# Output-projection weights loaded after the residual rows, and their splits placed later

## The edit

Five places change. SyncE issues xr[0], xr[1] and xr[2] ahead of all woB loads. VectorE makes the third piece of woA after the first softmax division (`normal_probs(0)`), and that division comes after `ya_lo_rows(2)`, `ya_lo_rows(3)` and `corner("P4", 3)`. ScalarE makes the high parts of woB in the order 0, 1, 2, 3 with pieces 2 and 3 behind the probabilities of row 1, and the waits of that order are changed to match.

```diff
@@ SyncE
-            for n, t in enumerate(IN_ORDER["P4"]):
-                if n in (1, 3):
-                    i = n // 2
-                    sp.wait_ge(wo_split, 3 + i)
-                    sp.dma_start(xr[i][:], xt[i]).then_inc(x_in[i], 16)
+            for i in range(2):
+                sp.wait_ge(wo_split, 3 + i)
+                sp.dma_start(xr[i][:], xt[i]).then_inc(x_in[i], 16)
+            sp.wait_ge(prod_done, in_at("P3", 3))
+            sp.dma_start(xr[2][:], xt[2]).then_inc(x_in[2], 16)
+            for t in IN_ORDER["P4"]:
                 sp.wait_ge(prod_done, in_at("P4", t))
                 for g in range(KV):
                     row = DA + (g * G + t) * DH
                     sp.dma_start(woB_raw[t][g * DH:(g + 1) * DH, :], w_out[row:row + DH, :]).then_inc(block_in[t], 16)
-            sp.dma_start(xr[2][:], xt[2]).then_inc(x_in[2], 16)
@@ ScalarE
                 if t == 0:
                     act_e.wait_ge(prod_done, in_at("P4", 1))
                 elif t == 2:
-                    act_e.wait_ge(c_out, corner_at("P3", 1))
-                elif t == 3:
                     act_e.wait_ge(ya_gated, 6)
...
             u_gelu(7)
-            woB_piece(2)
             probs_to_sbuf(0, 1)
-            woB_piece(3)
             woB_piece(0)
             yb_to_sbuf(0)
...
             ya_square(7)
             woB_piece(1)
+            woB_piece(2)
 
             for r in range(T):
                 if r + 1 < T:
                     probs_to_sbuf(r + 1, 0)
+                if r == 0:
+                    woB_piece(3)
@@ VectorE
             d_to_lo("D4", 3)
-            woA_piece(2)
             in_weight_lo("P4", 0)
...
-                dve.wait_ge(wo_hi_ready, HA + WOB_HI_ORDER.index(t) + 1)
+                dve.wait_ge(wo_hi_ready, HA + t + 1)
...
             corner("P4", 2)
-            normal_probs(0)
-            corner("P4", 3)
             ya_lo_rows(2)
             ya_lo_rows(3)
+            corner("P4", 3)
+            normal_probs(0)
+            woA_piece(2)
             woA_piece(3)
             ya_lo_rows(4)
```

More of the change, by code:

```diff
@@ L226, in hybrid_trunk_layer @@
     YA_ROWS = (2, 3, 4, 5, 0, 1, 6, 7)
-    WOB_HI_ORDER = (2, 3, 0, 1)
     YA_TOTALS = ((V[:, 2], 4), (roots[1], 6))
```

## What the kernel has to compute

```python
h = rms_norm(x, mix_norm_g)
u_a, v_a, q, k, v = split(h @ w_in)
y_a = spatial_gating(u_a, v_a, ...)            # 512 columns
y_b = window_sink_attention(q, k, v, ...)      # 512 columns
y_a = rms_norm(y_a, group_norm_g[:512])
y_b = rms_norm(y_b, group_norm_g[512:])
x = x + concatenate([y_a, y_b]) @ w_out        # the stage that the change touches
h = rms_norm(x, ffn_norm_g)
x = x + (silu(h @ w_gate) * (h @ w_up)) @ w_down
return rms_norm(x, final_norm_g)
```

## Where the time went without the edit

| | |
|---|---|
| device time, median of 3 runs | 925.73 us (925.27 to 925.76) |
| profiled execution | 925.27 us, span 923.5 us |
| TensorE (PE) busy | 911.4 us, 99% |
| VectorE (DVE) busy | 587.4 us, 64% |
| ScalarE (ACT) busy | 430.3 us, 47% |
| GpSimd (POOL) busy | 401.4 us, 43% |
| granted clock of TensorE, whole span | 0.998 |

### Profiler output for the unedited kernel

How to read it: one execution, slowest core, us unless ns; L and a number is a source line. 1 busy time by engine, 2 the same in 40 slices (tenths; PEclk the granted TensorE clock), 3 DMA queues, 4 the chain that set the end, 5 groups by cost and what they waited for, 6 DMA issues and landing times.

```text
span 923.5 us, 11961 instructions
## 1 busy us (share of the span) xinstructions
PE 911.4 (99%) x4229; PEld 748.2 (81%) x4229; DVE 587.4 (64%) x777; ACT 430.3 (47%) x836; POOL 401.4 (43%) x392
## 2 busy tenths in 40 slices
PE   9999999899999999999999999999999999999997
PEld 7888888677878878888888888888888888888885
DVE  5669789976677886373654645746446676544753
ACT  6657448666556543333433333324335354444451
POOL 1459633531234388466585574945753000000022
PEclk9999999999999999999999999999999999999999
DMA  9797553211242462735527346274467996666643
GB/s 334 234 261 229 126 169 94 69 69 69 92 123 84 115 192 78 242 95 180 187 87 239 112 162 205 70 238 131 143 197 259 333 394 208 202 186 202 184 141 132
DMA packets 151488, 158.56 MB, mean 172 GB/s; under 512 B 27577, under 2 KB 109061, under 8 KB 151429
## 3 DMA queue, kind: packets, MB, share of 16 engines
q1 hardware_dynamic: 150756, 157.40, 52.8%
q10 hardware_dynamic: 672, 0.40, 0.1%
HBM read 117.26 MB, written 40.50 MB: 171 GB/s over the span
## 4 chain that ended last, share of the span: by engine, by line
PE 89%; DVE 5%; issue 3%; ACT 1%; DMA 1%; POOL 1%; DVEq 0%; POOLq 0%; SPq 0%; ACTq 0%
PE ps L858 28%; PE ps L860 28%; PE ps L859 28%; PE ps L1124 1%; PE ps L977 1%; PE ps L1052 1%; PE ps L1029 1%; PE ps L1041 1%; DVE woB_lo L2028 1%; DMA A22s<-in_w_gate 1%; DVE ya L1898 0%; DVE P_lo L2104 0%; DVE S L2014 0%; ACT S L1459 0%; DVE T_lo L2091 0%
## 5 line engine op out<-in xcount | busy, mean ns | idle before, releaser
L2104 DVE TENSOR_TENSOR P_lo<-P_raw,P_hi 128x512 fp32r<-128x512 f32 x132 | 119.4, 921 | 86.7 <-ACT P_hi L1555 78.2
L858 PE MATMUL ps<-T_hi,P_hi 128*128 128x512 f32 x352 | 137.1, 390 | 0.0
L859 PE MATMUL ps<-T_lo,P_hi 128*128 128x512 f32 x352 | 136.9, 389 | 0.0
L860 PE MATMUL ps<-T_hi,P_lo 128*128 128x512 f32 x352 | 136.9, 389 | 0.0
L802 POOL TENSOR_TENSOR wd<-wd 128x256 f32<-128x256 f32 x88 | 80.0, 909 | 94.8 <-DMA wd<-in_w_down 89.6
L858 PE MATMUL ps<-rb_hi,ra_hi 128*128 128x512 f32 x308 | 119.8, 389 | 0.0
L859 PE MATMUL ps<-rb_lo,ra_hi 128*128 128x512 f32 x308 | 119.8, 389 | 0.0
L860 PE MATMUL ps<-rb_hi,ra_lo 128*128 128x512 f32 x308 | 119.8, 389 | 0.0
L1668 ACT ACTIVATE ra_hi<-ra 128x512 fp32r<-128x512 f32 x77 | 48.6, 632 | 98.3 <-DMA rb<-w_down_T 58.5
L648 POOL TENSOR_SCALAR late<-late 128x1 f32<-128x1 f32 x12 | 5.7, 478 | 191.2 <-ACT junk L1736 176.1
L2200 DVE TENSOR_TENSOR ra_lo<-ra,ra_hi 128x512 fp32r<-128x512 f32 x77 | 55.8, 725 | 38.1 <-ACT ra_hi L1668 37.9
(11 more groups left out here) (276 smaller groups left out, 2025.7 us busy)
## 6 DMA issues: line engine op xcount, KB each, us to landing
wd<-in_w_down SPq DMA_DIRECT2D x44, 256.0 KB, 3.4
w_down_T<-wd SPq DMA_DIRECT2D x22, 512.0 KB, 4.6
ra<-act_S SPq DMA_DIRECT2D x44, 256.0 KB, 2.7
rb<-w_down_T SPq DMA_DIRECT2D x44, 256.0 KB, 3.1
act_S<-Q SPq DMA_DIRECT2D x33, 256.0 KB, 3.7
ra<-act_A SPq DMA_DIRECT2D x33, 256.0 KB, 5.2
rb<-in_w_down SPq DMA_DIRECT2D x33, 256.0 KB, 6.0
P_raw<-in_w_gate SPq DMA_DIRECT2D x22, 256.0 KB, 3.7
```

The lines of the kernel that those rows point to most:

```text
L858: mm(dst, lhs[0], rhs[0], start=start, stop=False, skip_group_check=onto)
L859: mm(dst, lhs[0], rhs[1], start=False, stop=False, skip_group_check=onto)
L860: return mm(dst, lhs[1], rhs[0], start=False, stop=stop, skip_group_check=onto)
L2104: tt(w_l[p, m][:], src[:], w_h[p, m][:].bitcast(F32), ALU.subtract).then_inc(w_split, 1)
```

## On the chip

Slower: a run takes 1.1% more time than it did.

The changed kernel takes 935.81 us (median of 5 runs, 935.67 to 936.18) against 925.76 us for the kernel before in the same comparison (5 runs, 925.27 to 926.26): 10.05 us more, ratio 1.0109 with a 95% interval of 1.0094 to 1.0124. The forecast was 930.3 us, in a range of 928.2 to 932.6. The direction was right; the loss was more than twice the 4.5 us that were forecast.

A forecast was written before the change was run, and what follows sets the result against it. TensorE was taken to bound the kernel, busy 99% of the span; row 1's transposes start 4.4 us later (near 179.9 us, not 175.52), with little slack behind and perhaps some tenths more, giving 930.3 us, range 928.2 to 932.6.

The forecast's parts named there:

- The stretch from ScalarE's copy to the last small exponential: ScalarE, from yb_to_sbuf(0) to the last exponential: 7.5 us before, 1.70 of them idle, so 5.8 after, ending at 178.0.
- The step from the end of the exponentials to TensorE, 0.4 and 1.3 us: The softmax division between the last exponential and row 1's transposes: adds 0.4 and 1.3 us, so these start near 179.9.
- a load lands 3.5 to 5.6 us after issue, so block 0 is there near 171 us: woB loads queued behind xr: block 0, third of four, lands near 171 us; ScalarE's copy starts near 172.2, not 164.40.
- The later woB pieces may add some tenths: Behind row 1's transposes, where little has slack: the later woB pieces may add some tenths of a us.
- about 1.5 us too early: First softmax division, delayed by two low parts on VectorE: TensorE reaches the first transposes about 1.5 us too early.

## Looking back

### Why the prediction was wrong in size

The main cause of the 10.05 us is the place of the woB loads in the line of transfers. In the changed kernel all four blocks of woB (512 KB each) stand behind xr loads that wait for the last split of woA, and ScalarE meets block 0 ahead of its copy of the attention output. It waited 11.66 us for that block, and TensorE then 8.55 us for the probabilities of row 1, the second row, which ScalarE made late. With the woB loads alone put ahead of the xr loads, and every other part of the change kept, the kernel took 927.12 us against 925.98 before: 1.14 us are left of the loss.

- **Right: the path.** The prediction said that block 0 decides, that ScalarE stops in front of it, and that the delay reaches TensorE at the transposes of row 1's probabilities. The last split of woA was forecast to end near 163.2 us; the chain of waits shows it done at 163.0. The issues were forecast to take 4.2 us from there (three blocks and two loads of xr), which gives 167.4 us; the last load of block 0 was issued from 166.99 to 167.6. The stretch from ScalarE's copy to the last small exponential was forecast at 5.8 us and took 5.84 (175.80 to 181.64). The step from the end of the exponentials to TensorE, 0.4 and 1.3 us, took 1.8.
- **Wrong: "a load lands 3.5 to 5.6 us after issue, so block 0 is there near 171 us".** That term of the sum was mis-sized: the last load of block 0 took 7.7 us to land, ScalarE's copy started at 175.80 us and not at 172.2, and these 3.6 us are most of what the forecast missed. The forecast's own terms give 170.9 to 173.0 us for the block, and it went on with the lower end; the upper one would still have been 1.7 us short. The landing times came from a kernel that issued the blocks one by one as their buffers came free, where four loads were still under way when the last load of block 0 was issued, and it landed in 4.2 us. In the changed kernel six were under way. The DMA engines were about as full before (0.97 at 255 GB/s from 152.8 to 159 us, 1.02 at 244 GB/s in the wait), so the longer landing comes from the bytes ahead of the load. With block 0 moved from third to first among the four, ScalarE's wait fell by 4.30 us and the kernel took 931.44 us: 2.15 us for each block ahead, which is its transfer and more than the 1.2 us of its issue. The Trainium skill, "DMA: Bandwidth & Descriptors", section "Queues, rings and completion order", says that each DMA engine consumes the descriptors of its ring in order. The trace agrees: the eight woB loads landed in the order of their issue, the first after 5.3 us and the last after 8.6.
- **Left out: the granted clock.** The prediction carried the delay of row 1's transposes to the end one to one. In the 8.55 us in which TensorE had nothing to do its granted clock fell, and the 6.2 us of work behind the wait ran at 0.50, 1.2 GHz in place of 2.4. With 34 matmuls put into the wait the clock stayed at 1.00 and the stretch behind it was 1.81 us shorter in the trace. By the measured times the gain is about 1.0 us (a loss of 9.02 us in place of 10.05), so its size is less certain than its direction, as the intervals overlap. The Trainium skill, "TensorE: Matmul & The Clock Gate", section "What's actually happening", says that a gate lets through more or fewer of TensorE's clock pulses by how busy it has been. The trace agrees: 1.00 before the wait, 0.50 behind it.
- **About right: the small terms.** "The later woB pieces may add some tenths": 0.81 us of new waits were left behind row 1 with the clock held up. TensorE was to be "about 1.5 us too early" for the first division: it waited 1.18 us. The forecast start of row 1's transposes, 179.9 us, is 0.2 us more than its terms give (172.2, 5.8, 0.4 and 1.3).
- **The late third split of woA** delays the gate of all loads. With it put back in its old place the kernel took 934.51 us, 8.53 us above the kernel before, so it is worth about 1.5 us of the 10.05 (the intervals overlap; in the trace block 0 came 1.82 us earlier). With the woB loads in front and the split still late, 1.14 us were lost in all, so it acts through the loads.

Together, by the traces: the forecast delay of row 1's transposes was 4.4 us and the measured one 7.94, and the 3.5 us between them are the landing; 2.62 us came behind them, 1.81 from the clock and 0.81 from late pieces, and 0.16 were given back up to the end of the span.

### What to carry to other kernels

A landing time read from a trace holds for the traffic of that trace: when a change makes loads start together, count the bytes ahead of the one that is waited for, at the rate that such loads reach in a full stretch. In the trace of the changed kernel the loads landed in the order of issue. A wait for data that is needed late stops all that stands behind it on the same engine, so a load that waits for a buffer should not stand ahead of loads that could go at once. And when TensorE has a new wait of several microseconds, look at the granted clock behind it before you carry the delay on one to one.

### What the runs showed of the hardware

- A wait of 4.25 us, with block 0 first in line, was followed by slow work too: the logits behind it took 1.96 us, against 1.16 us behind the wait of 1.58 us in the kernel before. Making the wait half as long did not keep the clock up. It was 1.00 in that wait, 0.66 in the 2.5 us of work behind it, 0.57 in the next 2.0 us and 1.00 after that, where 6.2 us ran at 0.50 behind the wait of 8.55 us.
- How long the clock stays low differs between executions of one kernel. With the third split of woA back in its old place, one execution took 933.10 us with a granted clock of 0.995 over the span, the other three 934.37 to 934.67 us at 0.992. No trace shows the first one, so where its clock was higher is open.
- Freeing the line of one early transfer did not speed the others up: with xr[0] loaded 18 us earlier, the woB loads took 5.7 to 8.9 us from issue to landing, against 5.3 to 8.6 with it just ahead of them.
- The rate of the line depends on what is loaded. The woB loads of the changed kernel, 256 KB to 64 partitions each, landed 1.09 us apart, which is 241 GB/s. With the woB loads put in front, the xr loads behind them, 512 KB to 128 partitions each, landed 1.27 us apart, which is 414 GB/s. Why the two differ was not tried.
